# Moving deferred sums and zero stores between the stages of a two-block transformer kernel

### What does this kernel compute?

```python
mod = silu(c) @ w_ada + b_ada                  # six rows of 1024: sh1, sc1, gt1, sh2, sc2, gt2
h = rms_norm(x, g_pre_mix) * (1 + sc1) + sh1
proj = h @ w_in
y = concat(mla_attention(...), dsa_attention(...))      # 8 heads each; the second picks keys by index scores
x = x + gt1 * rms_norm(y @ w_o, g_post_mix)
h = rms_norm(x, g_pre_ffn) * (1 + sc2) + sh2
x = x + gt2 * rms_norm(moe_ffn(h), g_post_ffn)          # 4 of 32 experts for each token
...                                                      # second block: two layers
```

### What was edited?

Of the 35 pieces, 26 are handled beside the second attention, one at each unit from the twelfth on and two at units 18, 22, 26 and 30; 9 are left to the closing. The 11 first stores of zeros are issued in the middle stage and 21 in the first attention; none is left in the second attention and the closing. In the closing ScalarE scales the pieces at other places in its program.

```diff
--- before.py
+++ after.py
@@ -68,7 +68,8 @@
 RAW = 6
 PARTS = 7
 ADA_PARTS, MIX_PARTS = 5, 5
-LATE_FIRST, LATE_SECOND = 20, 15
+LATE_FIRST, LATE_SECOND = 26, 9
+ZEROS_FIRST = 11
 COPY_FROM, FIRST_SPLIT = 7, 3
 
 
@@ -583,8 +584,8 @@
                         exps(u)
                     if u >= 2:
                         copy(u - 2)
-                    if late is not None and u >= 6 and u % 4 != 3:
-                        late.scale(act, min(1, LATE_FIRST - late.scaling))
+                    if late is not None and u >= 12:
+                        late.scale(act, min(2 if u in (18, 22, 26, 30) else 1, LATE_FIRST - late.scaling))
     for s in (scores, biased, probs, turned, turned_sb, summed, done):
         s.passed(n)
     close(chains)
@@ -937,7 +938,7 @@
         sp.dma_start(self.wkv, W["w_kv_b"][0]).then_inc(self.weights_full.sem, 16)
 
 
-def middle_stage(core, pieces, proj, sel, latent, qT, kT, v, cos, sin):
+def middle_stage(core, pieces, proj, sel, latent, qT, kT, v, cos, sin, aside):
 
 
 
@@ -963,6 +964,7 @@
             @block.sync
             def _(sp):
                 pieces.load_ahead(sp, 0)
+                aside(sp, range(ZEROS_FIRST))
 
             @block.tensor
             def _(pe):
@@ -1114,14 +1116,14 @@
         qT = hT[0:QK1]
         kT = core.sb("mla_kT", [QK1, H1, S], ctx=ctx)
         v = core.sb("mla_v", [P, T, H1 * VDIM], ctx=ctx)
-        middle_stage(core, pieces, proj, sel, latent, qT, kT, v, cos, sin)
+        middle_stage(core, pieces, proj, sel, latent, qT, kT, v, cos, sin, aside)
         units = []
         for t in range(T):
             keys = (t + 1) * P
             for h in range(H1):
                 units.append((qT[:, h, t * P:(t + 1) * P], kT[:, h, 0:keys], core.mask[:, (T - 1 - t) * P:(T - 1 - t) * P + keys],
                               lambda j, h=h: v[:, j, h * VDIM:(h + 1) * VDIM], y[:, t, h * VDIM:(h + 1) * VDIM], keys))
-        attention_stage(core, units, QK1 ** -0.5, prepare, aside=lambda sp: aside(sp, range(E - LATE_SECOND // 3 - LATE_FIRST // 3)))
+        attention_stage(core, units, QK1 ** -0.5, prepare, aside=lambda sp: aside(sp, range(ZEROS_FIRST, E)))
 
 
 def selection(core, sel, best):
@@ -1146,7 +1148,7 @@
     return some
 
 
-def dsa_stages(core, proj, y, hT, posf, W, sel, aside, late):
+def dsa_stages(core, proj, y, hT, posf, W, sel, late):
 
     nc = core.nc
     qo, ko, vo = OFF1[3:6]
@@ -1197,11 +1199,7 @@
 
         
         def transfers(sp):
-            first = E - LATE_SECOND // 3 - LATE_FIRST // 3
-            for i in range(LATE_FIRST):
-                late.load(sp, 1)
-                if i % 3 == 2:
-                    aside(sp, range(first + i // 3, first + i // 3 + 1))
+            late.load(sp, LATE_FIRST)
 
         attention_stage(core, units, HD ** -0.5, alibi, aside=transfers, late=late)
 
@@ -1245,9 +1243,9 @@
             hT = core.sb("hT1", [P, KD, S], ctx=inner)
             best = core.sb("idx_best", [P, 8], ctx=inner)
             mla_stages(core, pieces, proj, sel, y, hT, cos, sin, latent, selection(core, sel, best), aside)
-            dsa_stages(core, proj, y, hT, posf, W, sel, aside, late)
+            dsa_stages(core, proj, y, hT, posf, W, sel, late)
         with ExitStack() as inner:
-            closing_stage(core, pieces, in_parts(inner), x, y, mod, proj, late, moe, W, aside)
+            closing_stage(core, pieces, in_parts(inner), x, y, mod, proj, late, moe, W)
         late.close()
         pieces.close()
 
@@ -1367,7 +1365,7 @@
         return [part[:, c % E_PARTS, half * BANK:(half + 1) * BANK] for part in (self.hi, self.lo)]
 
 
-def closing_stage(core, pieces, hT, x, y, mod, proj, late, moe, W, aside):
+def closing_stage(core, pieces, hT, x, y, mod, proj, late, moe, W):
 
 
 
@@ -1427,10 +1425,7 @@
                 sp.dma_start(before, W["before"]).then_inc(consts_in.sem, 16)
                 sp.dma_start(iota, W["iota"][:, 0:P]).then_inc(consts_in.sem, 16)
                 sp.dma_start(tok, W["tok"]).then_inc(consts_in.sem, 16)
-                for i in range(LATE_SECOND):
-                    late.load(sp, 1)
-                    if i % 3 == 2:
-                        aside(sp, range(E - LATE_SECOND // 3 + i // 3, E - LATE_SECOND // 3 + i // 3 + 1))
+                late.load(sp, LATE_SECOND)
                 sp.wait_ge(*pieces.low(first + 2 * PIECES))
                 for k in range(pieces.places):
                     moe.load(sp, moe.first_piece(0, k), moe.first_src(W, 0, k))
@@ -1579,7 +1574,7 @@
                         act.wait_ge(*turned(j + 1))
                         nc.scalar.activation(chunk(hT[0], j), part(j), ACT.Copy).then_inc(copied.sem, 1)
                     pieces.split_high(act, first + t + 1)
-                late.scale(act, 6)
+                late.scale(act, 5)
                 for t in range(T - 1):
                     first_half(t)
                 for q in range(1, PIECES):
@@ -1590,12 +1585,10 @@
                 sum_copy(1, 6)
                 of_y(0)
                 sum_copy(2, 4)
-                late.scale(act, 2)
+                late.scale(act, LATE_SECOND)
                 of_y(1)
-                late.scale(act, 2)
                 of_x(0)
                 of_y(2)
-                late.scale(act, LATE_SECOND)
                 of_x(1)
                 of_y(3)
                 copies(0)
```

### What does the profiler show before the change?

The page is one execution under the profiler, slowest core; times in us unless marked ns, Lnnn a source line. Parts: engine busy times, 40 slices in busy tenths (PEclk is TensorE's granted clock), DMA queues, the critical chain, the costliest instruction groups (busy, mean ns, idle before and its releaser), DMA issues. The chain is left out here.

```text
span 3103.7 us, 40916 instructions
## 1 busy us (share of the span) xinstructions
PE 2894.9 (93%) x13474; PEld 2291.0 (74%) x13474; DVE 2157.4 (70%) x3016; ACT 1632.3 (53%) x2149; POOL 162.3 (5%) x120
## 2 busy tenths in 40 slices
PE   7987986999999999999996888899999988999998
PEld 6655665788888888888884765688887765688887
DVE  5577576999999999999996565554445465454444
ACT  5333554788888888888883334332232334342222
POOL 0000550000000000000003000000000000000000
PEclk9956586999999999999996999999999999999999
DMA  6166584999999999999996220233222320233322
GB/s 236 55 246 238 203 293 159 357 383 388 391 389 381 382 389 389 392 379 382 389 382 231 75 68 28 82 96 102 89 88 104 102 60 28 88 95 100 97 77 93
DMA packets 292110, 660.07 MB, mean 213 GB/s; under 512 B 21306, under 2 KB 145994, under 8 KB 291988
## 3 DMA queue, kind: packets, MB, share of 16 engines
q1 hardware_dynamic: 276178, 603.54, 52.8%
q0 software_dynamic: 10272, 37.04, 3.2%
q10 hardware_dynamic: 5538, 17.87, 1.5%
HBM read 582.86 MB, written 75.50 MB: 212 GB/s over the span
## 5 line engine op out<-in xcount | busy, mean ns | idle before, releaser
L1358 DVE TENSOR_TENSOR weights_low<-pieces,weights_high 128x1024 fp32r<-128x1024 f32 x768 | 890.4, 1217 | 72.7 <-ACT weights_high L1351 63.5
L1351 ACT ACTIVATE weights_high<-pieces 128x1024 fp32r<-128x1024 f32 x768 | 804.4, 1061 | 202.5 <-PE banks L261 202.4
L259 PE MATMUL banks<-weights_high,xT_high 128*128 128x512 f32 x1024 | 403.4, 394 | 1.3 <-DVE weights_low L1358 1.3
L260 PE MATMUL banks<-weights_low,xT_high 128*128 128x512 f32 x1024 | 399.9, 391 | 0.0
L261 PE MATMUL banks<-weights_high,xT_low 128*128 128x512 f32 x1024 | 399.4, 390 | 0.0
L2218 ACT ACTIVATE weights_high<-pieces 128x1024 fp32r<-128x1024 f32 x192 | 200.8, 1053 | 321.0 <-DMA pieces<-in_w_up 250.0
L2222 DVE TENSOR_TENSOR weights_low<-pieces,weights_high 128x1024 fp32r<-128x1024 f32 x192 | 233.5, 1223 | 126.5 <-ACT weights_high L2218 125.8
L259 PE MATMUL banks<-hT_high,weights_high 128*128 128x512 f32 x704 | 281.6, 400 | 2.8 <-DVE hT_low L3244 2.8
L260 PE MATMUL banks<-hT_low,weights_high 128*128 128x512 f32 x704 | 274.5, 390 | 0.0
L261 PE MATMUL banks<-hT_high,weights_low 128*128 128x512 f32 x704 | 274.5, 390 | 0.0
L259 PEld LDWEIGHTS banks<-weights_high,xT_high 128*128 128x128 f32 x1024 | 192.9, 188 | 52.8 <-issue 13.5
(11 more groups left out here) (459 smaller groups left out, 4658.6 us busy)
## 6 DMA issues: line engine op xcount, KB each, us to landing
pieces<-in_w_mlp SPq DMA_DIRECT2D x768, 512.0 KB, 7.6
expert_out<-mask SPq DMA_DIRECT2D x32, 1536.0 KB, 14.7
pieces<-in_w_up SPq DMA_DIRECT2D x64, 512.0 KB, 3.9
pieces<-in_w_down SPq DMA_DIRECT2D x64, 512.0 KB, 3.3
pieces<-in_w_in SPq DMA_DIRECT2D x56, 512.0 KB, 4.7
pieces<-in_w_ada SPq DMA_DIRECT2D x48, 512.0 KB, 5.7
expert_out<-y ACTq DMA_DIRECT2D x32, 512.0 KB, 7.6
pieces<-in_w_out SPq DMA_DIRECT2D x16, 512.0 KB, 4.6
```

What stands on the lines that cost most here:

```text
L259: nc.tensor.matmul(out, a[0], b[0], start=start, stop=False)
L260: nc.tensor.matmul(out, a[0], b[1], start=False, stop=False)
L1351: self.core.nc.scalar.activation(self.hi[:, c % E_PARTS, :], self.raw[:, c % E_RAW, :], ACT.Copy).then_inc(self.high.sem, 1)
L1358: self.core.nc.vector.tensor_tensor(self.lo[:, c % E_PARTS, :], self.raw[:, c % E_RAW, :], self.hi[:, c % E_PARTS, :], ALU.subtract).then_ ...
```

### How fast was the old version?

| what | value |
|---|---|
| time, median of 3 runs | 3104.68 us (3095.62 to 3109.59) |
| the profiled execution's own time | 3105.49 us |
| its span | 3103.7 us |
| busy share TensorE / VectorE / ScalarE / GpSimd | 93% / 70% / 53% / 5% |
| GpSimd adds into `mod`: count, mean | 26, 2430 ns |
| GpSimd adds into `ffn_gate`: count, mean | 9, 2912 ns |
| bias of 256 keys (line 1196) while GpSimd is idle | 0.42 us |
| closing: sum into x of the third tile (line 1630), norm of the second (line 1639) | 3.25 us, 2.75 us |
| closing: one-column operation (line 1622) with no GpSimd add beside it | 0.15 us |
| DMA while the first attention stores zeros (200 to 232 us) | 367 GB/s |
| second attention, closing | about 294 to 389 us, 391 to 491 us |

### Did it help?

The edit hardly moved the run time (-0.26%).

| | before | after |
|---|---|---|
| time, median of 12 runs | 3108.16 us | 3099.0 us (3092.31 to 3101.8) |
| ratio after / before | | 0.9974 (95% interval 0.9963 to 0.9985) |
| span of the profiled execution | 3103.7 us | 3095.2 us |

The kernel became faster by 0.26%, that is 8.1 us by the ratio (0.0026 x 3108), between 5 and 11 us by its interval.

The account below looks back on a forecast made before the run. The bound was taken to differ by place: TensorE in the second attention, a VectorE-ScalarE chain in the closing. Savings of 2 us and 9 to 10 us summed to about 12, giving 3093 us, 8 times in 10 between 3083 and 3103.

Parts of the forecast that it names:

- GpSimd's adds beside the norm chain of the closing: Closing: six adds lengthen VectorE operations in the VectorE-ScalarE chain by 9.3 us; ending them earlier nets 9 to 10 us.
- 2 us saved in the second attention: Second attention: starting at unit 12 frees VectorE-paced small units of delayed biases, 2 to 4 us; net 2 us saved.
- the feared loss of 15 us: Second attention, units 16 to 31: biases delayed 2 us per add might reach TensorE, adding some 15 us, ending near 3110.
- the term that the forecast put at nothing: Middle stage, index scores: 11 zero transfers take some 47 us of DMA time, fitting within 48 us; no gain, no loss.
- The small terms of the closing: Closing: ScalarE's last scales leaving the chain gain perhaps 1 us; products of later tiles may give back 1 us.

### Why was the prediction right or wrong?

The forecast was 3093 us, 12 us less than the 3104.68 us known then, as 2 us from the second attention and 9 to 10 from the closing. The time is 3099.0 us, about 8 us less than the 3108.16 us that 12 runs of the kernel before took. By the stages of the two profiled executions the closing gave 9.65 us and the second attention nothing; the middle stage lost 4.08 us, and the two stretches that hold no part of the change gained 1.55 and 1.52 us. That the whole came to two thirds of the forecast is in part luck.

**The main cause, GpSimd's adds beside the norm chain of the closing: right.** In the closing (output projection, norms, routing) the norms form a chain that goes from tile to tile through VectorE and ScalarE. In the kernel before, six of GpSimd's adds of late pieces of `w_ada` ran beside it, and five VectorE operations took 2.2 + 2.1 + 1.5 + 2.0 + 1.5 = 9.3 us longer than the same operations without an add. In the changed kernel none is delayed: the chain shortened from 42.0 to 33.1 us, and the closing up to the first gather from 104.3 to 94.6 us, 9.7 us against the 9 to 10 forecast. The close match is in part luck: the chain gave 8.9 us, the work ahead of it 1.7, and the routing behind it took back 1.0. When four adds alone were held back into the chain, and nothing else was changed, the stage grew by 6.8 us, which is the sum of the four delays on VectorE (3.5 + 3.4), and the kernel fell back to a ratio of 0.9992 (0.9981 to 1.0002) to the kernel before. With only the split of the pieces moved, and zero stores left in the closing, the ratio was 0.9967 (0.9956 to 0.9979): the whole gain. With only the zero stores moved it was 1.0003 (0.9994 to 1.0013): none of it.

The delayed operations all read two operands from SBUF, and they seem to wait for an add in progress rather than to run slower: in the kernel before, a 128x1 operation took 2.33 us and ended at 439.13 us, where the pair of adds beside it ended too (439.11). Beside adds, an operation of VectorE with its first operand in PSUM and its second in SBUF kept its 0.75 us (in the kernel with four adds held back), and a one-operand 128x1 operation kept its 0.14 us (in the kernel before, at 444.28 us). The Trainium skill has this in "SBUF — State Buffer", section "Who interferes with whom": a VectorE instruction with two SBUF inputs contends with a GpSimd instruction that reads SBUF; the pair of ports that the two engines share is an exclusive lock, and the order of issue decides who waits. The traces here agree, with the 2.33 us against 0.16.

**Step that failed: 2 us saved in the second attention, because its small units were paced by VectorE.** It measured 98.96 us before and 99.20 after. VectorE's part did come true: the bias of 256 keys fell from 1421 to 594 ns in the mean. But VectorE did not pace the small units: the time of the stage was already set by TensorE at its lower clock (0.50). Its timeline before shows no wait from the one at 295.68 us to the end of the stage, not even in the small units, and the timeline after shows none from 297.69 us on. The last wait and the scores of the 18th and the last unit, before, then after, then with the zero stores moved alone:
```profile
295.68 0.33 PE L515 MATMUL banks<-ident,att_probs 128*128 128x128 f32 x1 [1.00 <-ACT att_probs L572]
...
323.27 1.65 PE L507 MATMUL banks<-hT 64*128 64x384 f32 x2
...
377.23 2.07 PE L507 MATMUL banks<-hT 64*128 64x512 f32 x2
```
```profile
297.69 0.48 PE L516 MATMUL banks<-ident,att_probs 128*128 128x128 f32 x1 [1.00 <-ACT att_probs L573]
...
325.94 1.65 PE L508 MATMUL banks<-hT 64*128 64x384 f32 x2
...
379.90 2.07 PE L508 MATMUL banks<-hT 64*128 64x512 f32 x2
```
```profile
297.80 0.47 PE L516 MATMUL banks<-ident,att_probs 128*128 128x128 f32 x1 [1.00 <-ACT att_probs L573]
...
326.03 1.65 PE L508 MATMUL banks<-hT 64*128 64x384 f32 x2
...
379.99 2.07 PE L508 MATMUL banks<-hT 64*128 64x512 f32 x2
```
The third kernel has the old split, the changed one the new; TensorE runs the same in both, some 0.1 us apart from start to end. ScalarE's exponentials of the first, 17th and 26th unit show what became of VectorE's gain; timeline before, then after:
```profile
295.13 0.40 ACT L572 ACTIVATE att_probs<-att_scores,att_negmax 128x128 f32<-128x128 f32 x1 [2.40 <-DVE att_negmax L550]
...
325.35 0.62 ACT L572 ACTIVATE att_probs<-att_scores,att_negmax 128x384 f32<-128x384 f32 x1 [2.83 <-DVE att_negmax L550]
...
353.97 0.72 ACT L572 ACTIVATE att_probs<-att_scores,att_negmax 128x512 f32<-128x512 f32 x1 [1.78 <-DVE att_negmax L550]
```
```profile
297.14 0.40 ACT L573 ACTIVATE att_probs<-att_scores,att_negmax 128x128 f32<-128x128 f32 x1 [1.98 <-DVE att_negmax L551]
...
325.91 0.61 ACT L573 ACTIVATE att_probs<-att_scores,att_negmax 128x384 f32<-128x384 f32 x1 [1.16 <-DVE att_negmax L551]
...
356.64 0.72 ACT L573 ACTIVATE att_probs<-att_scores,att_negmax 128x512 f32<-128x512 f32 x1 [0.65 <-DVE att_negmax L551]
```
The changed kernel starts 2.01 us behind, is only 0.56 behind at the 17th unit, and 2.67 at the 26th, as TensorE is from the 18th unit to the last. ScalarE and VectorE ran ahead of TensorE for a while and then lost their lead; TensorE waited for neither. The kernel with the old split but no zero stores in the stage took 99.17 us, so neither the places of the adds nor six more of them count here. That also disposes of the feared loss of 15 us: the longer biases (1430 and 1259 ns in the mean) reached no one. The one shorter stage, 97.06 us with the split moved alone, had a granted clock of 0.70 in its first 13 us, where the changed kernel had 0.58.

**The middle stage, for which no change was forecast: no effect of the zero stores shown, but a loss in the traces.** It took 52.5 us before and 56.6 after, at granted clocks of 0.86 and 0.80. The zeros filled the DMA engines (share 1.03), and yet the kernel with the split moved alone, which has none there and is the kernel before up to that point, took 58.1 us at 0.77. Two more executions with the zeros took 56.6 and 56.1. The stage follows the granted clock, and that varied without the zeros at least as far as with them. Five profiled executions cannot say whether the zeros move it a little. The whole kernel with only the zeros moved is not shown to be slower, but its interval (0.9994 to 1.0013) leaves room for up to 4 us, so the term that the forecast put at nothing stays open.

**The small terms of the closing.** About 1 us was to come from ScalarE's scales leaving the chain, and 1 us to be given back by later tiles of the product. The first does not show: from the one-column operation of the second tile to the last turned rows the chain shortened from 35.28 to 26.02 us, and these 9.3 us are the five delays alone. The second was 0.36 us: that operation came 7.11 us behind the same one of the first tile in place of 6.75. The stage ahead of the chain gained 1.7 us, but it did so with either half of the change alone (1.2 us with the zero stores moved, 1.8 with the split), so its cause is not shown. The routing behind the chain lost 0.96 us: TensorE was at the lower clock for the last sum (0.50 from 466 to 484 us), whose four matmuls of 512 columns took 3.76 us in place of 1.96.

### What carries over to other kernels?

Work moved to GpSimd because it is idle is not free for VectorE: look at which VectorE operations with two SBUF operands stand beside it, and compare their durations with the same operation elsewhere in the trace. Put such work beside a stage that TensorE bounds, where the delays are absorbed (here 26 adds took no longer than 20, 99.20 against 99.17 us), and keep it out of a chain that goes from engine to engine (here six adds cost 9 us). When a stage lasts longer in one trace, look first at the granted clock and at a kernel that is the same up to that point.

### What did the runs show of the hardware?

The granted clock of TensorE in the middle stage differed between executions of the same instructions, 0.86 and 0.77, with 52.5 and 58.1 us for the stage, with neither zero stores nor GpSimd work beside it. That is more than half of the gain that the change made. A 128x1 operation on VectorE that takes 0.16 us was held for 2.2 us, to the end of the add beside it, so the delay there went by what was left of the add and not by the length of the delayed operation.
